# The middle tile of the expert combination moved to GpSimd and ScalarE in a two-layer hybrid diffusion step

## The edit

The middle tile (t = 1) no longer goes through `combine` and `gain_bias` on VectorE. ScalarE multiplies its `x` by ALPHA and scales both of its gathered rows; GpSimd adds them, multiplies by `gate_b` and adds to `x`. VectorE takes the tile's statistics, between its work on tile 0 and tile 2. ScalarE then centres and scales the tile into `fetched[3]`, and GpSimd applies gain and bias in two operations. GpSimd's small operations for the other tiles stand in the same queue, in between. The next layer's `pre_stats` of tile 1 now stands behind VectorE's whole work on tile 2. The waits on `gained`, `first_gated` and the final stores are renumbered for it.

```diff
--- before.py
+++ after.py
@@ -302,6 +302,8 @@
         who_ready, table_ready, from_ready = sem("who_ready"), sem("table_ready"), sem("from_ready")
         lead_ready, lead_slots, lead_index, lead_in = (sem(f"lead_{n}") for n in ("ready", "slots", "index", "in"))
         gates_ready, first_gated = sem("gates_ready"), sem("first_gated")
+        mid_gated, mid_added, mid_root, mid_centred, mid_gained = (
+            sem(f"mid_{n}") for n in ("gated", "added", "root", "centred", "gained"))
         moe_done = sem("moe_done")
         kind_ready = sem("kind_ready")
         up_in = [sem(f"up_in{q}") for q in range(BUFS)]
@@ -1196,14 +1198,25 @@
                 block_out(first + near + 1, near)
                 block_out(first + near + 2, near + 1)
                 act.wait_ge(gates_ready, L + 1)
-                for t in range(TILES):
-                    act.wait_ge(pick_in[2 * t], 16 * (L + 1))
-                    act.activation(fetched[2 * t], fetched[2 * t], copy, scale=gates[:, 0, t:t + 1]).then_inc(first_gated, 1)
+                act.activation(x[:, 1, :], x[:, 1, :], copy, scale=ALPHA).then_inc(mid_gated, 1)
+                act.wait_ge(pick_in[0], 16 * (L + 1))
+                act.activation(fetched[0], fetched[0], copy, scale=gates[:, 0, 0:1]).then_inc(first_gated, 1)
+                for a in range(2):
+                    act.wait_ge(pick_in[2 + a], 16 * (L + 1))
+                    act.activation(fetched[2 + a], fetched[2 + a], copy, scale=gates[:, a, 1:2]).then_inc(mid_gated, 1)
+                act.wait_ge(pick_in[4], 16 * (L + 1))
+                act.activation(fetched[4], fetched[4], copy, scale=gates[:, 0, 2:3]).then_inc(first_gated, 1)
                 with act.If(L < DEPTH - 1):
                     pre_normalise(L + 1, 0)
                     modulate_first(L + 1)
+                act.wait_ge(mid_root, 2 * (L + 1))
+                act.activation(fetched[3], x[:, 1, :], ACT.Identity, scale=lnv[:, 1, 1:2],
+                               bias=lnv[:, 1, 2:3]).then_inc(mid_centred, 1)
             for t in range(TILES):
-                act.wait_ge(gained, 6 * (DEPTH - 1) + 3 + t + 2)
+                if t == 1:
+                    act.wait_ge(mid_gained, 2 * DEPTH)
+                else:
+                    act.wait_ge(gained, 5 * DEPTH + t // 2)
                 act.dma_start(y_prompt if t == 0 else y_sample[(t - 1) * P:t * P, :], x[:, t, :]).then_inc(x_out, 16)
             act.wait_ge(x_out, 48)
             act.wait_ge(state_out, 64 * DEPTH + 16)
@@ -1660,12 +1673,11 @@
 
                 def combine(t):
                     a, b = fetched[2 * t], fetched[2 * t + 1]
-                    dve.wait_ge(first_gated, 3 * L + t + 1)
+                    dve.wait_ge(first_gated, 2 * L + t // 2 + 1)
                     dve.wait_ge(pick_in[2 * t + 1], 16 * (L + 1))
                     link(stt(a, b, gates[:, 1, t:t + 1], a, ALU.mult, ALU.add))
                     link(tt(a, a, gate_b[:, min(t, 1), :], ALU.mult))
                     residual(t, a)
-                    norm_stats(L, 9 + t, x[:, t, :])
 
                 link(tt(v16(9), v16(8), v16(2), ALU.mult))
                 link(dve.tensor_reduce(st[:, 0:3], v16(9).rearrange("p (t e) -> p t e", t=TILES), AX.X, ALU.add))
@@ -1680,11 +1692,20 @@
                 dve.sem_inc(gates_ready, 1)
                 dve.wait_ge(gate2_in, 16 * (L + 1))
                 dve.wait_ge(ln_in_s, (2 * L + 2) * 16)
-                for t in range(TILES):
-                    combine(t)
-                    gain_bias(t, 9 + t)
-                    with dve.If(L < DEPTH - 1):
-                        pre_stats(t, L + 1)
+                combine(0)
+                norm_stats(L, 9, x[:, 0, :])
+                gain_bias(0, 9)
+                with dve.If(L < DEPTH - 1):
+                    pre_stats(0, L + 1)
+                dve.wait_ge(mid_added, L + 1)
+                norm_stats(L, 10, x[:, 1, :])
+                combine(2)
+                norm_stats(L, 11, x[:, 2, :])
+                gain_bias(2, 11)
+                with dve.If(L < DEPTH - 1):
+                    dve.wait_ge(mid_gained, 2 * (before_last(L) + 1))
+                    pre_stats(1, L + 1)
+                    pre_stats(2, L + 1)
 
 
         @block.gpsimd
@@ -1736,7 +1757,7 @@
             pool.sem_inc(gcol_ready, 1)
             with pool.Fori(0, DEPTH) as L:
                 restart()
-                pool.wait_ge(gained, 6 * L + 1)
+                pool.wait_ge(gained, 5 * L + 1)
                 stop_here(pool, "pool")
                 pool.dma_start(ln_b[:, :, :], ln_in[L, 0:2].partition_broadcast(P)).then_inc(ln_in_s, 16)
 
@@ -1836,10 +1857,31 @@
                         pool.indirect_dma_start(fetched[2 * t + a], None, moe_d[:, :],
                                                 bass.IndirectOffsetOnAxis(ridx[:, a, t:t + 1], 0))\
                             .then_inc(pick_in[2 * t + a], 16)
-                for t in range(TILES):
-                    rstd(L, 9 + t)
-                    with pool.If(L < DEPTH - 1):
-                        pre_rstd_of(L + 1, t)
+                pool.wait_ge(mid_gated, 3 * (L + 1))
+                stop_here(pool, "pool")
+                link(pool.tensor_tensor(fetched[2], fetched[2], fetched[3], ALU.add))
+                pool.wait_ge(gate2_in, 16 * (L + 1))
+                link(pool.tensor_tensor(fetched[2], fetched[2], gate_b[:, 1, :], ALU.mult))
+                rstd(L, 9)
+                pool.tensor_tensor(x[:, 1, :], x[:, 1, :], fetched[2], ALU.add).then_inc(mid_added, 1)
+                with pool.If(L < DEPTH - 1):
+                    pre_rstd_of(L + 1, 0)
+                rstd(L, 10)
+                pool.wait_ge(rstd_ready, 9 * L + 8)
+                stop_here(pool, "pool")
+                link(pool.tensor_scalar(lnv[:, 1, 2:3], mv[:, 1, 0:1], lnv[:, 1, 1:2], -1.0, ALU.mult, ALU.mult))
+                pool.sem_inc(mid_root, 2)
+                pool.wait_ge(mid_centred, L + 1)
+                pool.wait_ge(ln_in_s, (2 * L + 2) * 16)
+                pool.tensor_tensor(fetched[3], fetched[3], ln_b[:, 0, :], ALU.mult).then_inc(mid_gained, 1)
+                rstd(L, 11)
+                pool.wait_ge(mid_gained, 2 * L + 1)
+                pool.tensor_tensor(x[:, 1, :], fetched[3], ln_b[:, 1, :], ALU.add).then_inc(mid_gained, 1)
+                pool.wait_ge(mid_gained, 2 * L + 2)
+                stop_here(pool, "pool")
+                with pool.If(L < DEPTH - 1):
+                    pre_rstd_of(L + 1, 1)
+                    pre_rstd_of(L + 1, 2)
                 with pool.If(L < DEPTH - 1):
                     pool.wait_ge(moe_done, L + 2)
                     stop_here(pool, "pool")
```

## The computation

```python
def _post_norm(x, y, g, b):
    return _layer_norm(DEEPNORM_ALPHA * x + y) * g + b

def _layer(x, cond, ...):
    ...
    h = _layer_norm(x) * (1 + scale1) + shift1      # start of a layer
    ... = _in_proj(h, w_in)
    ...
    h = _layer_norm(x) * (1 + scale2) + shift2
    x = _post_norm(x, gate2 * _moe(h, w_router, b_router, w1, w3, w2), ln2_g, ln2_b)
    return x, ctx_state
```

## Where the time went without the edit

| | |
|---|---|
| time, median of 3 runs | 929.68 us (929.44 to 930.47) |
| the profiled execution | 925.57 us, span 923.9 us |
| TensorE busy | 738.1 us (80%) |
| VectorE busy | 318.3 us (34%) |
| ScalarE busy | 216.4 us (23%) |
| GpSimd busy | 110.3 us (12%) |
| TensorE between 476.5 and 483.3 us | granted clock 0.54, busy 6.77 of 6.80 us |
| TensorE between 483.3 and 535 us | granted clock 1.00, busy throughout |

### Profiler output for the unedited kernel

How to read it: one execution, slowest core, us unless ns; L and a number is a source line. 1 busy time by engine, 2 the same in 40 slices (tenths; PEclk the granted TensorE clock), 3 DMA queues, 4 the chain that set the end, 5 groups by cost and what they waited for, 6 DMA issues and landing times.

```text
span 923.9 us, 13456 instructions
## 1 busy us (share of the span) xinstructions
PE 738.1 (80%) x4038; PEld 467.3 (51%) x4039; DVE 318.3 (34%) x757; ACT 216.4 (23%) x508; POOL 110.3 (12%) x162
## 2 busy tenths in 40 slices
PE   4899999877983799999149999987799349899810
PEld 1685565545862454545038655555488225445400
DVE  0203203553597300010282221245628761000137
ACT  0421011554011122322124001055500112122310
POOL 0420100000001111113243000000000111011030
PEclk9899999999997799999759999999999669999955
DMA  9992496597066998796492423329421389952141
GB/s 375 407 311 112 155 400 233 208 382 313 8 228 251 383 419 310 270 428 230 150 365 105 177 91 110 130 78 390 194 92 46 121 358 418 424 198 98 47 160 68
DMA packets 38036, 213.45 MB, mean 231 GB/s; under 512 B 7025, under 2 KB 7617, under 8 KB 21073
## 3 DMA queue, kind: packets, MB, share of 16 engines
q1 hardware_dynamic: 19152, 157.39, 43.0%
q0 software_dynamic: 12352, 40.99, 12.2%
q10 hardware_dynamic: 6464, 14.23, 4.3%
HBM read 194.70 MB, written 27.33 MB: 240 GB/s over the span
## 4 chain that ended last, share of the span: by engine, by line
PE 67%; DVE 13%; issue 7%; DMA 6%; ACT 2%; POOL 2%; ACTq 1%; SPq 0%; DVEq 0%; POOLq 0%
PE psum L552 20%; PE psum L705 8%; PE psum L549 7%; PE psum L639 6%; PE psum L714 6%; PE psum L731 4%; PE psum L503 3%; PE psum L742 3%; PE psum L684 3%; PE psum L487 3%; DMA big<-in_weights 2%; DMA v_sb<-h_rows,gcol 1%; POOL shared L1836 1%; PE psum L571 1%; DVE stats L1220 1%
## 5 line engine op out<-in xcount | busy, mean ns | idle before, releaser
L552 PE MATMUL psum<-big 128*128 128x384 f32 x576 | 186.8, 486 | 0.0
L552 PEld LDWEIGHTS psum<-big 128*128 128x128 f32 x576 | 109.1, 190 | 74.8
L1656 DVE SCALAR_TENSOR_TENSOR shared<-shared,psum 128x256 f32<-128x256 f32 x28 | 11.8, 421 | 227.5 <-ACT shared L1141 227.5
L639 PE MATMUL psum<-big 128*128 128x256 f32 x384 | 83.4, 379 | 1.6 <-ACT big L1070 1.6
L639 PEld LDWEIGHTS psum<-big 128*128 128x128 f32 x384 | 72.8, 190 | 11.8 <-issue 2.0
L714 PE MATMUL psum<-big,shared 128*64 128x256 f32 x576 | 74.4, 416 | 3.8 <-ACT shared L1130 2.2
L705 PE MATMUL psum<-big,shared 128*128 128x512 f32 x160 | 72.3, 606 | 0.7 <-issue 0.4
L549 PE MATMUL psum<-big 128*128 128x256 f32 x288 | 66.4, 392 | 1.2 <-ACT big L953 1.2
L549 PEld LDWEIGHTS psum<-big 128*128 128x128 f32 x288 | 56.3, 197 | 10.0 <-ACT big L953 2.0
L714 PEld LDWEIGHTS psum<-big,shared 128*64 128x64 f32 x576 | 45.9, 150 | 27.9 <-issue 9.9
L487 PE MATMUL psum<-const,big 128*128 128x128 f32 x104 | 20.0, 316 | 40.9 <-ACT big L946 28.7
(11 more groups left out here) (262 smaller groups left out, 850.6 us busy)
## 6 DMA issues: line engine op xcount, KB each, us to landing
big<-in_weights SPq DMA_DIRECT2D x80, 1024.0 KB, 7.1
big<-in_experts SPq DMA_DIRECT2D x22, 2048.0 KB, 14.6
big<-in_experts SPq DMA_DIRECT2D x22, 1024.0 KB, 11.5
moe_rows<-ln_b POOLq DMA_DIRECT2D x3, 3584.0 KB, 26.7
moe_rows<-shared ACTq DMA_DIRECT2D x10, 512.0 KB, 3.1
moe_rows<-shared ACTq DMA_DIRECT2D x36, 128.0 KB, 7.0
ln_b<-in_ln POOLq DMA_DIRECT2D x4, 1024.0 KB, 7.8
gate_b<-mod_rows POOLq DMA_DIRECT2D x4, 1024.0 KB, 7.6
```

The source lines that it names most:

```text
L552: ins = pe.matmul(bank(name)[:, 0:T], w[piece][:, k, part * P:(part + 1) * P], hT[:, k, :], start=(k == 0), stop=(k == KC - 1))
L639: ins = pe.matmul(out, mix[:, k, t * P:(t + 1) * P], w[:, k, :], start=(k == 0), stop=(k == KC - 1), skip_group_check=True)
```

## Measured

Change in run time: +1.4%.

The changed kernel takes 942.22 us (939.42 to 944.86, 4 runs); the kernel before, run with it, 929.56 us. The ratio is 1.0141, with a 95% interval of 1.0116 to 1.0167: 12.7 us slower.

What follows compares the result with a forecast made beforehand. The prediction saw a serial tail at both layer ends, with TensorE idle and VectorE doing three tiles. It summed 929.7 + 10 (middle tile late) + 1.5 (clock) - 1 (last layer) = 940 us, range 933 to 945.

Steps and rivals of the forecast that it cites:

- TensorE waits at layer 0's end and carries the delay on: First layer's end: TensorE is back to back once tile 0 is normalised, so a delay there is carried to the end.
- Tile 0 comes 3.4 us later: First layer's end: GpSimd adds and multiplies (4.6 us) before tile 0's root, which ends at 468.8 instead of 465.4.
- The middle tile 10 us late at TensorE: First layer's end: the middle tile's chain ends at 496.6, its transposes began at 486.58; TensorE starts it about 10 us later.
- the root was counted as 1.66 and the small steps as 3.9 us: Middle tile's chain, first layer: tile 2's root 1.66 us and three small GpSimd steps 3.9 us, run one after another.
- The clock, 1.5 us within 0 to 3.4: After TensorE's new idle stretch, first layer: the granted clock may fall again, costing 0 to 3.4 us, counted as 1.5.
- The last layer wins 1 us: Last layer's end: tiles 1 and 2 ready near 917.5 and 916.5 to 918, against 919.2; only about 1 us won.
- The middle tile and tile 2 were foretold for 917.5 and 916.5 to 918 us: Last layer's end: the same sum as in the first layer puts tile 1 at about 917.5, tile 2 at 916.5 to 918.
- The two latent tiles are then stored together, as foretold: Last layer's end: the two stores of tiles 1 and 2 run together, so only about 1 us is won.

## Afterwards

### Why the prediction was right in its total and not in all its terms

The main cause of the 12.7 us is the width of GpSimd's five 128x1024 operations in each layer: 2.34 us each, when nothing holds them up, where VectorE needs 1.23, in a chain that ends at TensorE or at the last store, and keeping VectorE waiting while they run. Two kernels that compute the same values, with GpSimd's operations at 8 columns in one and at the full width in the other, took 936.98 and 959.77 us (both leave out most of the middle tile's results, and so send tokens elsewhere and run two more expert blocks than the kernel before). How much of the price is duration and how much is waiting, no run separates. This chip's ratio of the two engines, 2.34 to 1.23, agrees with the Trainium skill, page "GPSIMD Engine Reference", section "Engine selection", which puts elementwise work with two inputs at about twice VectorE's time.

The prediction was 940 us (933 to 945), slower at 0.92. Point by point:

- **TensorE waits at layer 0's end and carries the delay on: right.** The time from tile 2's transposes to the next gather is 388.2 us before and 388.6 us after; nothing of the delay is taken back.
- **Tile 0 comes 3.4 us later, because its root stands behind GpSimd's sum and product: 3.0 measured, but by other terms.** VectorE's work on tile 0, from its first wide instruction to the end of gain and bias, became 5.35 us longer (8.83 to 14.18): 3.04 us of waiting for the root where it was 0.54, and two instructions of 1.28 us that took 2.13 and 3.28 us beside GpSimd's wide operations. Then the three small steps on GpSimd ahead of tile 0's normalising gave back 2.5 us. They had taken 3.8 us before, while VectorE ran wide two-input instructions beside them, and took 1.3 us now, beside VectorE's statistics. With the root moved ahead of the sum and product the kernel took 941.04 us, so the root's place itself is worth next to nothing; what costs is the total of the wide work.
- **The middle tile 10 us late at TensorE: the mechanism was right, the size was 7.5.** The chain ran in the order foretold (tile 0's modulation, centring, product, tile 2's root, sum, statistics, small steps, normalising), but the root was counted as 1.66 and the small steps as 3.9 us, and they took 0.55 and 1.3. Both rows of the kernel before held waiting for VectorE in them, and the prediction took it for work. In the other direction it had no term for VectorE's blocked instruction on tile 2, which kept the middle tile's statistics waiting for 1.3 us (from 494.11 to 495.44 us).
- **The clock, 1.5 us within 0 to 3.4: 2.8 measured.** After 5.82 us of idle time TensorE was granted 0.50 (1.2 GHz, half of its other level), and its next stretch, with the same instructions and no idle time in it, grew from 11.25 to 14.07 us.
- **The last layer wins 1 us: this step failed.** It loses 2.8 us, alone as well: with the change in the last layer only, the kernel took 930.61 us beside 927.79. The middle tile and tile 2 were foretold for 917.5 and 916.5 to 918 us of the trace before, which is 31.5 and 30.5 to 32 us behind the first gather, with no terms written out; they were ready after 33.5 and 34.5 us. No term for VectorE's waiting beside GpSimd's operations stood in the forecast. Four of its instructions of 1.28 us together took 10.76 instead of 5.12 us beside GpSimd's operations, and tile 0's root was waited for 3.04 us. That used up the middle tile's five instructions that VectorE no longer runs (6.3 us of busy time before): VectorE's last instruction ends 34.5 us after the first gather, 33.2 before. The two latent tiles are then stored together, as foretold, and the end comes 6.2 us after VectorE's last instruction instead of 4.7. With GpSimd cut to 8 columns there the kernel took 920.45 us beside 926.88, so a gain was there to be had, and the widths ate it.
- **What was missing altogether: the exclusion.** It was not a term of the sum, though the trace of the kernel before showed it, where the same reciprocal root took 1.67 us at one place and 0.55 at another, and VectorE's instruction beside the latter 1.31 instead of 1.28:

```profile
898.46 1.67 POOL L1713 TENSOR_TENSOR lnv<-lnv,half 128x1 f32<-128x1 f32 x1 [5.24 <-DVE lnv L1227]
...
907.76 1.31 DVE L1409 SCALAR_TENSOR_TENSOR x<-x,mv,ln_b 128x1024 f32<-128x1024 f32 x1
907.80 0.55 POOL L1713 TENSOR_TENSOR lnv<-lnv,half 128x1 f32<-128x1 f32 x1 [7.68 <-DVE lnv L1227]
```

  One wide GpSimd operation for which no one waits, added to the kernel before, stretched VectorE's instruction from 1.28 to 2.84 us and the time by 0.41% (0.19 to 0.62%). The Trainium skill, page "SBUF — State Buffer", section "Who interferes with whom", states the rule: a VectorE instruction with two SBUF inputs contends with a GpSimd instruction that reads SBUF, whoever issues first holds the port for its whole instruction, and a VectorE instruction with a single SBUF input, outside the modes that use two ports, does not contend. The traces agree: 3.28 for 1.28 us with two wide inputs, 1.42 us unchanged for the statistics.

That the total came within 2.2 us of the measured 942.22 is partly luck, because the errors have opposite signs: 2.5 us too much for the middle tile, 1.3 too little for the clock, 3.8 too little for the last layer.

### What to carry to other kernels

In this kernel, work moved from VectorE to GpSimd was paid twice where VectorE's instructions read two wide tiles: at about twice the duration on GpSimd (2.34 against 1.23 us), and as waiting on VectorE while it ran (3.28 instead of 1.28 us). Some 6.4 us could have been won at the last layer had the moved operations cost next to nothing, and at full width 2.8 us were lost. Before moving work into an in-order queue, list the small steps that stand in it for other tiles, and read a small operation's duration beside what the other engine does at that moment, since it may be mostly waiting.

In an experiment that leaves work out, what depends on the values (here the router and the number of expert blocks) changes too. Compare with a partner that computes the same values, or cut only behind the last use.

### What the runs showed of the hardware that was not expected

- The exclusion works both ways and for tiny operations. GpSimd's root of one column took 1.64 to 1.67 us where the trace has it begin 0.05 or 0.06 us behind a wide VectorE instruction, and 0.55 us where it began 0.04 us behind one, which then took 1.31 instead of 1.28 us; beside no such instruction it took 0.55 us too. So a few hundredths of a microsecond decided which of the two waited. GpSimd's product took 3.20 us when it began inside a VectorE instruction, and the one by the gain, clear of any, 2.35 us.
- A GpSimd subtraction whose three operands are the same 128x1024 columns took 1.88 us, against 2.34 us for additions and products of operands in different places. Whether the places or the operation made the difference, no run shows.
- An idle time of TensorE of 5.82 us was followed by half the clock (granted 0.50). In the kernel with GpSimd's operations at 8 columns one of 1.65 us was not: the granted clock stayed at 1.00, and the next transposes took 1.16 us instead of 1.97.
